# Reordering the opening, the passage and the end of a two-layer decoder kernel on eight cores

**Profiler page.** The page is one execution under the profiler, slowest core; times in us unless marked ns, Lnnn a source line. Parts: engine busy times, 40 slices in busy tenths (PEclk is TensorE's granted clock), DMA queues, the critical chain, the costliest instruction groups (busy, mean ns, idle before and its releaser), DMA issues.

```text
span 633.9 us, 20077 instructions; the slowest of 8 cores (623.5 to 633.9 us)
## 1 busy us (share of the span) xinstructions
PE 587.0 (93%) x7424; PEld 468.2 (74%) x7424; DVE 430.5 (68%) x980; ACT 331.3 (52%) x666; POOL 217.9 (34%) x239
## 2 busy tenths in 40 slices
PE   1779978699999999999999989999999999999994
PEld 0424766667777677778777878888888888888884
DVE  3538475687667677666566775777777777777763
ACT  3535444257667766667566424445555545555423
POOL 1010250213333213333135334444444444554432
PEclk9978998799999999999999989999999999999998
DMA  7948900265666768653656752011111111211011
GB/s 216 296 183 274 340 19 3 78 223 151 179 193 167 214 171 226 155 214 104 126 111 134 138 164 68 36 69 69 69 69 68 69 67 70 68 69 69 35 69 67
DMA packets 24976, 80.94 MB, mean 128 GB/s; under 512 B 2929, under 2 KB 3057, under 8 KB 24882
## 3 DMA queue, kind: packets, MB, share of 16 engines
q1 hardware_dynamic: 20274, 71.27, 34.0%
q0 software_dynamic: 4608, 8.39, 8.8%
HBM read 61.30 MB, written 26.74 MB: 139 GB/s over the span
## 4 chain that ended last, share of the span: by engine, by line
PE 86%; DVE 5%; DMA 3%; issue 2%; SPq 2%; ACT 1%; POOL 0%; DVEq 0%; ACTq 0%; POOLq 0%
PE ps L434 47%; PE ps L427 26%; DMA main<-w_gla 3%; PE ps L587 1%; PE ps L480 1%; PE ps L651 1%; PE ps L552 1%; PE ps L562 1%; PE ps L570 1%; PE ps L555 1%; DVE main L1351 1%; PE ps L594 1%; DVE main L1360 1%; SPq L841 1%; PE ps L671 1%
## 5 line engine op out<-in xcount | busy, mean ns | idle before, releaser
L434 PE MATMUL ps<-main 128*128 128x128 bf16 x5440 | 325.3, 221 | 3.9 <-DVE main L1371 2.2
L434 PEld LDWEIGHTS ps<-main 128*128 128x128 bf16 x5440 | 315.9, 99 | 8.4 <-issue 4.2
L427 PE MATMUL ps<-main 128*128 128x512 bf16 x816 | 192.2, 387 | 2.4 <-DVE main L1301 1.5
L427 PEld LDWEIGHTS ps<-main 128*128 128x128 bf16 x816 | 78.3, 100 | 90.5 <-issue 13.7
L1059 ACT ACT_TABLE_LOAD x16 | 20.5, 1283 | 123.4 <-DVE main L1408 123.4
L1670 POOL TENSOR_TENSOR main<-main 128x1024 bf16<-128x1024 f32 x13 | 30.8, 2366 | 157.8 <-ACT main L971 148.9
L1660 POOL TENSOR_TENSOR main<-main 128x512 f32<-128x512 f32 x31 | 39.4, 1272 | 91.5 <-ACT main L963 91.5
L1022 ACT ACTIVATE main<-ps 128x256 bf16<-128x256 f32 x64 | 23.7, 385 | 79.9 <-PE ps L555 71.4
L1697 POOL TENSOR_TENSOR main<-main 128x512 f32<-128x512 f32 x16 | 20.4, 1275 | 108.0 <-ACT main L1075 108.0
L1692 POOL TENSOR_TENSOR main<-main 128x512 bf16<-128x512 f32 x34 | 43.0, 1268 | 21.9 <-DVE main L1462 11.2
L1404 DVE BATCH_NORM_STATS2 main<-ps 128x6 f32<-128x512 f32 x34 | 23.8, 699 | 31.9 <-PE ps L427 31.9
(11 more groups left out here) (129 smaller groups left out, 756.4 us busy)
## 6 DMA issues: line engine op xcount, KB each, us to landing
main<-w_gla SPq DMA_DIRECT2D x32, 512.0 KB, 9.0
main<-x SPq DMA_DIRECT2D x17, 512.0 KB, 5.2
main<-st SPq DMA_DIRECT2D x16, 512.0 KB, 5.0
x_kept<-main SPq DMA_DIRECT2D x16, 512.0 KB, 5.9
sts<-main SPq DMA_DIRECT2D x16, 512.0 KB, 6.3
main<-w_cmlp POOLq DMA_DIRECT2D x32, 256.0 KB, 6.8
main<-x_kept SPq DMA_DIRECT2D x16, 512.0 KB, 4.7
y<-main SPq DMA_DIRECT2D x16, 512.0 KB, 2.9
```

What stands on the lines that cost most here:

```text
L427: done = pe.matmul(ps[:, 0:512], lhsT=hT[:, kt, :], rhs=w3[:, kt, c0:c0 + 512], start=(kt == 0), stop=(kt == 7))
L434: done = pe.matmul(ps[:, col(r)], lhsT=w3[:, kt, c0 + r * 128:c0 + r * 128 + 128], rhs=hT[:, kt, :], start=(kt == 0), stop=(kt == 7))
```

**Starting point.**

| | before |
|---|---|
| median of the runs (lowest to highest) | 631.22 us (630.2 to 631.28) |
| the profiled execution, its own time | 635.61 us |
| span of its slowest core (core 5) | 633.9 us |
| spans of the eight cores | 623.5 to 633.9 us |
| PE busy | 587.0 us, 93% |
| DVE busy | 430.5 us, 68% |
| ACT busy | 331.3 us, 52% |
| POOL busy | 217.9 us, 34% |

**Computes.**

```python
def trunk(x, gla_states, ...):
    h = rmsnorm(x, norm_g[0])
    q, k, v, gate, a_low = split(h @ w_in)
    log_a = log_sigmoid(a_low @ w_a_up + b_a_up) / 16
    o, s = gla_chunked(q * DK ** -0.5, k, v, log_a, s0, chunk)
    x = x + (rmsnorm(o, g_onorm) * silu(gate)) @ w_out
    h = rmsnorm(x, norm_g[1])
    u, v, gate = split(h @ w_in)
    v = layernorm(v, g, b)
    x = x + (u * (tril(w_spatial) @ v + b_spatial) * silu(gate)) @ w_out
    return rmsnorm(x, norm_final), s, v
```

**Patch.** The lists of all five engines are reordered around the opening, the passage and the end.

- *Loads.* w_spatial and the constants come behind piece 7 and tile 3, b_spatial behind piece 11, tiles 4 and 5 behind pieces 19 and 27.
- *Opening.* Tile 3's squares are added on DVE (`tree(3)`) and not on POOL; its square, root and scaling move with it. Tile 0's adds come ahead of the cast of the gate's weights. PE's ws and wsum go behind v(2,1); wsum(0) takes the 32 columns that are used. Tile 4's square goes behind the gates of tiles 0 and 1 in the second half. Casts 24 to 31 are dealt out anew among ACT, POOL and DVE, and casts 21 to 23 come one step later.
- *Passage.* ACT makes the bf16 states of tiles 1 to 3 (`gla_Sbf`, semaphore `Sbf_pro`), DVE those of later tiles (`Sbf_dve`); `P_dve` counts the updates alone. On PE, v(4,1), q(4) and k(4) come earlier and g(4,0), g(4,1) and ones(5) later; DVE's and ACT's lists follow.
- *Squares.* `gla_rms` writes the squares of o to a buffer whose content is dead (`squares`); the wait for ogT goes from it to `gla_og`, and it waits for `enc` instead.
- *Step to layer 1's MLP.* DVE's copy of ogT(16) goes ahead of the first tile's normalisation.
- *End.* y(15,0), its add and its square move into the last turn, and a load of the Exp table goes behind the last gates.

```diff
@@ -27,7 +27,7 @@
-A_CAST = ("dve", "act", "dve", "dve") * 4 + ("dve",) * 8 + ("pool", "dve", "pool", "act") * 2
+A_CAST = ("dve", "act", "dve", "dve") * 4 + ("dve",) * 8 + ("act", "pool", "dve", "pool", "act", "pool", "pool", "act")
@@ -241,6 +241,9 @@
+    def squares(t):
+        return (cum_more[2] if t < 4 else spb).bitcast(BF16)
@@ -676,21 +691,21 @@
         gla_v(0, 0)
         ones_direct(1)
         ones_direct(2)
-        setup_ws()
         gla_alow(1)
         gla_gate_up(1)
         gla_v(1, 0)
         gla_alow(2)
         gla_gate_up(2)
         gla_v(2, 0)
-        setup_wsum(0)
-        setup_wsum(1)
         gla_v(0, 1)
         gla_v(1, 1)
-        ones(3)
+        ones_direct(3)
         gla_v(2, 1)
+        setup_ws()
         gla_alow(3)
+        setup_wsum(0)
         gla_gate_up(3)
+        setup_wsum(1)
         gla_v(3, 0)
         gla_v(3, 1)
         gla_g(0, 0)
@@ -719,28 +734,28 @@
         gla_alow(4)
         gla_v(4, 0)
         gla_gate_up(4)
+        gla_v(4, 1)
         gla_o(2)
         gla_S(2)
         gla_kT(3)
         gla_scores(3)
-        gla_v(4, 1)
         gla_ogT(1)
-        gla_g(4, 0)
+        gla_q(4)
         gla_o(3)
         gla_S(3)
         gla_out(1, 0)
-        gla_g(4, 1)
         gla_ogT(2)
-        ones(5)
-        gla_q(4)
+        gla_k(4)
+        gla_out(1, 1)
         gla_out(2, 0)
         gla_ogT(3)
-        gla_k(4)
-        gla_out(1, 1)
-        gla_out(2, 1)
         gla_kT(4)
         gla_scores(4)
+        gla_out(2, 1)
+        gla_g(4, 0)
         gla_out(3, 0)
+        gla_g(4, 1)
+        ones(5)
         gla_kT(0)
         gla_scores(0)
         gla_out(3, 1)
@@ -800,13 +815,13 @@
         mlp_v(NT - 1, 1)
+        mlp_y(NT - 2, 0)
         ones_f(NT - 3)
...
         mlp_u(NT - 1, 1)
-        mlp_y(NT - 2, 0)
         mlp_y(NT - 2, 1)
@@ -868,21 +883,23 @@
-        sp.dma_start(out=wsall[:, :, :], in_=cws_d.rearrange("s (g t) -> s g t", g=4)).then_inc(ws_in, 16)
...
+        for i in range(5, 8):
+            load_wA(i)
+        load_x(3)
+        sp.dma_start(out=wsall[:, :, :], in_=cws_d.rearrange("s (g t) -> s g t", g=4)).then_inc(ws_in, 16)
...
-        load_wA(5)
-        load_wA(6)
-        load_x(3)
+        for i in range(8, 12):
+            load_wA(i)
...
-        for i in range(7, 20):
+        for i in range(12, 20):
...
-        for i in range(20, 26):
+        for i in range(20, 28):
...
-        for i in range(26, 32):
+        for i in range(28, 32):
@@ -1017,9 +1040,10 @@
             if c > 0:
-                act.wait_ge(ogT_pe, c)
+                act.wait_ge(rs4_act, 3 * c)
+            act.wait_ge(enc_act, max(t, 2) + 1)
             for h in range(4):
-                done = act.activation(out=og[:, hsl(h)], in_=banks[bk("o", (t, h // 2))][:, (h % 2) * 256:(h % 2) * 256 + 256],
+                done = act.activation(out=squares(t)[:, hsl(h)], in_=banks[bk("o", (t, h // 2))][:, (h % 2) * 256:(h % 2) * 256 + 256],
                                       func=AF.Square, accum_out=SSQ4[p][:, h:h + 1])
@@ -1027,10 +1051,20 @@
+        def gla_Sbf(t):
+            act.wait_ge(P_dve, 4 * t)
+            act.wait_ge(el_dve, t)
+            if t > 1:
+                act.wait_ge(o_pe, t)
+            for h in range(4):
+                act.activation(out=Sbf[:, h, :], in_=Pst[:, h, :], func=AF.Identity,
+                               scale=el[t % 4][:, h:h + 1]).then_inc(Sbf_pro, 1)
...
+                act.wait_ge(rs4_act, 9)
@@ -1095,15 +1129,15 @@
         norm_rs(2)
         gla_softplus(1)
         cast_A(5)
-        norm_sq(3)
         gla_v(1, 0)
         gla_softplus(2)
         gla_v(2, 0)
+        norm_sq(3)
         gla_v(0, 1)
+        gla_v(1, 1)
         norm_rs(3)
-        gla_v(1, 1)
+        gla_v(2, 1)
         cast_A(9)
-        gla_v(2, 1)
         gla_softplus(3)
         gla_v(3, 0)
         gla_ec(0)
@@ -1114,30 +1148,34 @@
         gla_gate(1, 0)
         gla_gate(2, 0)
         gla_gate(3, 0)
-        norm_sq(4)
         gla_gate(0, 1)
         gla_gate(1, 1)
+        norm_sq(4)
         gla_gate(2, 1)
         gla_gate(3, 1)
         exp_table(1)
         norm_rs(4)
         gla_ec(1)
         gla_ec(2)
+        cast_A(24)
         gla_ec(3)
         norm_sq(5)
         gla_enc(1)
         gla_enc(2)
+        cast_A(28)
         gla_enc(3)
         gla_rms(1)
-        cast_A(27)
+        gla_softplus(4)
+        gla_Sbf(1)
+        gla_rms(2)
         gla_v(4, 0)
-        gla_softplus(4)
-        gla_rms(2)
         gla_v(4, 1)
         gla_ec(4)
         gla_enc(4)
+        gla_Sbf(2)
         cast_A(31)
         gla_rms(3)
+        gla_Sbf(3)
         norm_rs(5)
         gla_gate(4, 0)
         gla_gate(4, 1)
@@ -1176,13 +1214,14 @@
                 mlp_rsf(s - 2)
+            mlp_sqf(s - 1, 0)
             if s < NT - 1:
-                mlp_sqf(s - 1, 0)
                 mlp_sqf(s - 1, 1)
...
             mlp_gate(s)
-        mlp_sqf(NT - 2, 0)
+            if s == NT - 1:
+                exp_table(NT - 2)
         mlp_sqf(NT - 2, 1)
@@ -1238,16 +1277,17 @@
+        def tree(n):
+            dve.wait_ge(sq_act, n + 1)
+            sq = sq_buf(n)
+            dve.tensor_tensor(out=sq[:, 0:512], in0=sq[:, 0:512], in1=sq[:, 512:1024], op=ALU.add).then_inc(tree_dve, 1)
+            dve.wait_ge(tree_dve, n + 1)
+            dve.tensor_tensor(out=sq[:, 0:256], in0=sq[:, 0:256], in1=sq[:, 256:512], op=ALU.add).then_inc(tree_dve, 1)
+            dve.wait_ge(tree_dve, n + 2)
+            dve.tensor_tensor(out=acc[n % 2][:, :], in0=sq[:, 0:128], in1=sq[:, 128:256], op=ALU.add).then_inc(tree_dve, 1)
@@ -1495,72 +1537,69 @@
         cast_A(3)
         gla_scan(0)
         norm_h(1)
+        cast_A(4)
         gla_alow(1)
-        cast_A(4)
         norm_h(2)
         cast_A(6)
         gla_alow(2)
         gla_scan(1)
         cast_A(7)
+        gla_scan(2)
+        tree(3)
+        cast_A(8)
+        norm_h(3)
         setup_ident()
         setup_ws()
-        norm_h(3)
-        cast_A(8)
-        gla_scan(2)
         gla_alow(3)
         cast_A(10)
         cast_A(11)
         gla_scan(3)
+        setup_C(0)
         cast_A(12)
-        setup_C(0)
+        setup_C(1)
         cast_A(14)
         cast_A(15)
-        setup_C(1)
         cast_A(16)
         cast_A(17)
         cast_A(18)
         cast_A(19)
         cast_A(20)
+        gla_qe(0)
         cast_A(21)
-        gla_qe(0)
+        gla_qe(1)
         cast_A(22)
-        gla_qe(1)
+        gla_qe(2)
         cast_A(23)
-        gla_qe(2)
         gla_qe(3)
         gla_ke(0)
+        cast_A(26)
         gla_ke(1)
         gla_kN(1)
         gla_scT(1)
         gla_ke(2)
-        cast_A(25)
         gla_kN(2)
+        gla_ke(3)
         gla_scT(2)
-        gla_ke(3)
         gla_P(1)
-        gla_Sbf(1)
         gla_alow(4)
         gla_og(1)
         gla_P(2)
-        gla_scan(4)
-        gla_Sbf(2)
         gla_kN(3)
         gla_scT(3)
         gla_ogT(1)
-        cast_A(29)
+        gla_scan(4)
         gla_og(2)
         gla_P(3)
+        gla_qe(4)
         gla_ogT(2)
         gla_og(3)
-        gla_Sbf(3)
+        gla_ke(4)
         gla_x1(1, 0)
-        gla_qe(4)
         gla_ogT(3)
-        gla_x1(2, 0)
-        gla_ke(4)
         gla_x1(1, 1)
         gla_kN(4)
         gla_scT(4)
+        gla_x1(2, 0)
         gla_x1(2, 1)
         sample_kd()
         gla_x1(3, 0)
@@ -1598,9 +1637,9 @@
         mlp_aggr(0)
+        gla_ogT(NT - 1)
         mlp_vn(0)
         mlp_wsR(0)
-        gla_ogT(NT - 1)
         norm_h(NT + 1)
@@ -1627,7 +1666,6 @@
-        mlp_x2(NT - 2, 0)
@@ -1709,15 +1747,14 @@
-        tree(3)
...
-        cast_A(24)
+        cast_A(25)
...
-        cast_A(26)
+        cast_A(27)
+        cast_A(29)
+        cast_A(30)
...
-        cast_A(28)
...
-        cast_A(30)
...
```

More of the change, by code:

```diff
@@ L20 @@
 NPRO = 4
-NDIR = 3
+NDIR = 4
 NX = 5
@@ L303, in build @@
     dummy_act = sem("dummy_act")
-    o_pe, S_pe, S_dve = sem("o_pe"), sem("S_pe"), sem("S_dve")
+    o_pe, S_pe, P_dve, Sbf_dve, Sbf_pro = [sem(n) for n in ("o_pe", "S_pe", "P_dve", "Sbf_dve", "Sbf_pro")]
     rs4_act, og_dve, ogT_pe, ogT_dve = sem("rs4_act"), sem("og_dve"), sem("ogT_pe"), sem("ogT_dve")
@@ L389, in wait_h, with wait_Sbf @@
             eng.wait_ge(h_pool, n - NPRO + 1)
+    def wait_Sbf(eng, t):
+        if t < NPRO:
+            eng.wait_ge(Sbf_pro, 4 * t)
+        else:
+            eng.wait_ge(Sbf_dve, 4 * (t - NPRO) + 4)
     def tree_at(n, k):
@@ L462, in setup_wsum @@
             pe.wait_ge(init_pool, 4)
-            pe.matmul(ps[:, 0:512], lhsT=onesD[:, :], rhs=flat((wsT_s, wsT_p)[i]), start=True, stop=True).then_inc(wsum_pe, 1)
+            if i == 0:
+                pe.matmul(ps[:, 0:32].rearrange("p (a b) -> p a b", a=4), lhsT=onesD[:, :], rhs=wsT_s[:, :, 0:8],
+                          start=True, stop=True).then_inc(wsum_pe, 1)
+            else:
+                pe.matmul(ps[:, 0:512], lhsT=onesD[:, :], rhs=flat(wsT_p), start=True, stop=True).then_inc(wsum_pe, 1)
```

(28 more changed lines are left out.)

20 lines of the change are left out of this document (12 added, 8 removed).

**Effect.** New time over old: 0.9864, so faster.

622.79 us against 631.19, the medians of four runs each; ratio 0.9864, 95% interval 0.9835 to 0.9894. The gain of 8.4 has the forecast's sign and lies in its range, but 14.0 were forecast. The profiled run took 623.67.

A forecast was written before the change was run, and what follows sets the result against it. PE was taken to idle in the opening, passage, step to layer 2 and end. Terms summed to -18.8 on core 5 (616.8) and -13.7 on core 7 (617.4); forecast 617.2 us, range 610 to 624.

The forecast's parts named there:

- a passage that gains nothing: Rival: ACT's chain from o(1) to o(4) is longer than counted and brings a second low stretch; 622.7, chance 0.2.
- the three signs: Signs of being wrong: DMA waits in g or q projections; kT(1) waiting over 1; low stretch behind new waits on every core.
- Opening, steps (a) to (g), -8.2: Start to v(3,0): reordered products, earlier piece 7, tile 3's sum, masks and wsum bring v(3,0) to 40.9; bounds -5 to -9.
- Sum of tile 4, +1.5: Between v(3,0) and kT(1): the later square makes PE wait for POOL's adds at ones(4); bounds 0 to +4.
- Cast 26, +0.7: Before kT(1): cast 26 on DVE, ahead of ke(1) beside POOL's norm_h(4), delays kT(1); bounds 0 to +1.7.
- the rival priced at 0.05: The lock on cast 26: its halves each wait for a POOL instruction, 2.2 more than counted; 619.4, chance 0.05.
- Passage, -8.2: o(1) to o(4) on core 5 falls from 46.6 to 38.4, one low stretch included; bounds -4 to -10.
- its three waits: In the passage PE waits for ACT: o(2) for state 1, 1.4; ogT(1) for v(4,0)'s bank, 2.1; o(3) for state 2, 2.9.
- Step to layer 2, -4.0: Before mix(0): out(16,0) no longer waits, 2.24, and 1.8 lost to the low level goes; -2.2 where the level held.
- mix(0) keeps 0.9 of cover: In the step to layer 2: after ogT(16)'s copy moves ahead of the vn steps, mix(0) still has 0.9 of cover.
- End, -0.6: Last outputs 1.5 earlier by the moved table load, less 0.9 of lost cover before y(16,0); bounds -1.6 to +0.5.
- its +0.9: In the end: y(15,0) no longer stands between mix(16) and y(16,0), so PE waits for POOL's second z, +0.9.

The follow-up runs named there:

- the four with extra products: Runs adding PE products of constants in the opening to the changed kernel: alone 620.65 us; in three combinations with other edits 609.17, 608.32 and 611.79 us.
- the run: Changed kernel with one line moved: cast 26 on DVE stands ahead of ke(0) instead of between ke(0) and ke(1); 618.93 us, 0.9818 of the kernel before.
- the joined kernel: Changed kernel plus cast 26 ahead of ke(0), ACT's passage reordered, state 1 before softplus(4), tile 4's square back, extra PE products; 609.17 us, 0.9652 of before.

**Why the prediction came out as it did.**

That the time lies in the range is in part luck. The range reached to 624 for a passage that gains nothing, 622.7, and the measured 622.79 is next to that; but the passage gained about what was forecast (8.5 on core 5, 5.1 on the mean of the cores), and what was missing went elsewhere. Two of the three signs that the prediction named for being wrong came true: kT(1) waits 2.0 on all eight cores, and each core has matmuls at the low level behind ogT(1) or o(3) (the sum itself had one such stretch, on core 5).

- *Opening, steps (a) to (g), -8.2*: the order of the steps was right, the sum was not. The step that failed is costing each row at its duration of before. It took -3.3 on core 5. Over the eight profiled executions (one of each kernel) whose opening is the change's own, v(3,0), forecast at 40.9, starts at 41.2 on the mean of the cores (47.1 before), but on the slowest core of each at 42.5 to 45.8. gate_up(3) of a core lies between 36.9 and 44.5, of the slowest between 41.1 and 44.5; in the four with extra products the slowest comes at 39.6 to 40.0. So the forecast was that of a mean core, and the slowest, which sets the time, loses part of the gain at 1.2 GHz. The kernel before had shown that this happens: its ones(2) took 3.65 on core 0 and 3.33 on core 7, against 2.02 on core 5. What a core draws was not settled: breaks in PE's work go with it (core 5 above), and in the four executions with extra products the late ones are missing, though 3.75 for ones(1) is not. No run took the opening's other parts (loads, masks, the sum of tile 3) apart.
- *Sum of tile 4, +1.5*: 1.3 of wait and the hop, right. What the sum had at nothing between v(3,0) and kT(1) are the wait of k(0), 1.2, and the 2.8 that core 5 no longer lost at the low level; that the stretch came out near its forecast on this core is luck.
- *Cast 26, +0.7*: wrong. The forecast took the short end "since cast 26 is two instructions"; each of the two stood for a whole POOL instruction, 3.2 more in all. That is the rival priced at 0.05, and the run put it at 3.7 of mean span with the low stretch behind it. The Trainium skill, page SBUF — State Buffer, section Who interferes with whom, has whoever issues first hold the shared port pair for its whole instruction. The two ends in the rows above agree, and ke(1), which reads PSUM, is not held up (0.68).
- *Passage, -8.2*: -8.5 on core 5, with its three waits at 1.6, 2.6 and 1.7 (forecast 1.4, 2.1, 2.9) and one low stretch behind one of them; the other cores gained 2.2 to 7.4 (forecast about 5.5), as four of them took 40.2 to 41.7. The state multiplies took 1.69, forecast 1.5. The waits were read right, their need was not: those of o(2) and ogT(1) came from ACT's order alone and are gone in the joined kernel.
- *Step to layer 2, -4.0*: -3.7 up to mix(0), where the low level was worth 1.6 (64 matmuls took 5.36 against 3.74) and not 1.8, and -2.7 net. The failed step is "mix(0) keeps 0.9 of cover": mix(0) itself didn't wait, x1 and z behind it did, 1.0.
- *End, -0.6*: -0.6 without the 1.0 behind mix(0), and undoing y(15,0) puts its +0.9 at 0.8 on the mean of the cores, 0.3 in the joined kernel.

**What to carry to other kernels.**

A two-part cast of DVE beside POOL cost one POOL instruction for each part here (4.11 instead of 0.87); put it where POOL idles, even if that is one step earlier. An engine that gets new work (ACT's states) needs its whole queue reordered by who waits for what, and a price paid beside a neighbour must be taken anew when the same change moves the neighbour. PE started before its data were there gained nothing that could be told. A forecast for eight cores needs the slowest one: rows of one core at the high level say nothing of a core that runs them at the low one.

**What was not expected of the hardware.**

The granted clock read 1.00 where PE, by its durations, ran at half speed; windows of PE, changed kernel, core 5 (stretch, length, busy and matmuls, granted clock, DMA share, GB/s):

```profile
18.00:23.00 5.00, 4.17 (x17) 1.00 0.94 322
```

Here 16 matmuls took 3.76, against 2.02 at the high level; so in this core's opening the durations tell the level, not that column. Later they agree: 0.53 from 81.6 to 85.2 us, where 32 matmuls took 3.52. And the same opening on eight cores with the same program differed by 7.6 us in one execution (gate_up(3) at 36.96 on core 0, 44.53 on core 5).
